# Convolution tiles of a hybrid decoder layer in a wide form, halves added by VectorE

**Profiler page.** One profiled execution on the slowest core, in us unless ns is written; L12 is line 12 of the kernel. 1 busy time (PEld: TensorE's weight loads), 2 busy tenths in 40 slices (PEclk: granted clock), 3 DMA queues, 4 the chain that ended last, 5 costly groups with the idle time before them and its releaser, 6 DMA issues.

```text
span 532.7 us, 8844 instructions
## 1 busy us (share of the span) xinstructions
PE 524.3 (98%) x3085; PEld 459.5 (86%) x3085; DVE 451.7 (85%) x717; ACT 375.5 (70%) x639; POOL 61.8 (12%) x102
## 2 busy tenths in 40 slices
PE   8999999999999999999999999999999999999995
PEld 6998888888889879998888788899888888888894
DVE  6898999999999884878789756679899999999975
ACT  6866777777777574867997864676576776777754
POOL 1002000000000300442632102000000000000015
PEclk9999999999999999999999999999999999999999
DMA  8967556587565546567635244427655676555602
GB/s 261 320 237 243 173 178 219 184 256 237 171 218 179 182 110 215 160 211 278 217 101 216 79 157 160 159 80 222 223 191 170 223 236 217 176 165 175 217 1 80
DMA packets 69975, 99.85 MB, mean 187 GB/s; under 512 B 1941, under 2 KB 55393, under 8 KB 69938
## 3 DMA queue, kind: packets, MB, share of 16 engines
q1 hardware_dynamic: 68336, 94.48, 54.3%
q0 software_dynamic: 1456, 4.59, 2.4%
q10 hardware_dynamic: 146, 0.27, 0.1%
HBM read 98.27 MB, written 1.06 MB: 186 GB/s over the span
## 4 chain that ended last, share of the span: by engine, by line
PE 87%; ACT 5%; DMA 3%; DVE 2%; issue 1%; SPq 1%; POOL 0%; POOLq 0%; DVEq 0%; ACTq 0%
PE bank L2093 22%; PE bank L2122 15%; PE bank L1946 12%; PE bank L2096 11%; PE bank L1948 11%; PE bank L1947 11%; DMA raw<-in_w_in 2%; ACT decay L1110 1%; ACT w_hi L724 1%; PE bank L2202 1%; DMA x<-in_x 1%; ACT xbc L1128 1%; SPq L448 1%; PE bank L2391 1%; DVE w_lo L1286 0%
## 5 line engine op out<-in xcount | busy, mean ns | idle before, releaser
L1286 DVE TENSOR_TENSOR w_lo<-raw,w_hi 128x1024 fp32r<-128x1024 f32 x126 | 153.8, 1224 | 31.6 <-ACT w_hi L724 31.1
L724 ACT ACTIVATE w_hi<-raw 128x1024 fp32r<-128x1024 f32 x126 | 130.4, 1052 | 14.0 <-PE bank L1948 10.2
L2093 PE MATMUL bank<-hT_both,w_hi 128*128 128x512 f32 x512 | 126.8, 390 | 0.0
L2093 PEld LDWEIGHTS bank<-hT_both,w_hi 128*128 128x128 f32 x512 | 95.9, 188 | 21.1
L2096 PEld LDWEIGHTS bank<-hT_both,w_lo 128*128 128x128 f32 x512 | 69.8, 190 | 5.0
L2096 PE MATMUL bank<-hT_both,w_lo 128*128 128x256 f32 x512 | 71.4, 282 | 0.0
L909 ACT ACTIVATE conv_acc<-bank 128x512 f32<-128x512 f32 x64 | 38.4, 600 | 41.8 <-PE bank L2096 41.8
L1946 PE MATMUL bank<-w_hi,hT_both 128*128 128x512 f32 (+1 forms) x176 | 66.0, 375 | 0.8 <-DVE hT_both L1381 0.3
L1946 PE MATMUL bank<-hT_both,w_hi 128*128 128x256 f32 x224 | 63.8, 285 | 0.0
L1948 PE MATMUL bank<-w_hi,hT_both 128*128 128x512 f32 (+1 forms) x176 | 63.6, 361 | 0.0
L1947 PE MATMUL bank<-w_lo,hT_both 128*128 128x512 f32 (+1 forms) x176 | 63.5, 361 | 0.0
(11 more groups left out here) (308 smaller groups left out, 964.7 us busy)
## 6 DMA issues: line engine op xcount, KB each, us to landing
raw<-in_ffn_w SPq DMA_DIRECT2D x54, 1024.0 KB, 5.4
raw<-in_w_in SPq DMA_DIRECT2D x16, 1024.0 KB, 5.7
kv_tok<-in_ffn_w SPq DMA_DIRECT2D x10, 1024.0 KB, 6.1
raw<-in_w_out SPq DMA_DIRECT2D x6, 1024.0 KB, 4.8
x<-in_x SPq DMA_DIRECT2D x4, 256.0 KB, 3.9
kv_tok<-in_ffn_w SPq DMA_DIRECT2D x4, 256.0 KB, 5.1
z_silu<-in_ffn_w SPq DMA_DIRECT2D x4, 256.0 KB, 5.4
norm_w<-cs_heads POOLq DMA_DIRECT2D x2, 512.0 KB, 5.2
```

Of the source, the lines that this page charges most:

```text
L724: act.activation(by_tile(dst) if columns else dst, src, ACT.Copy).then_inc(hi_ready, 1)
L1286: dve.tensor_tensor(lo, src, hi, ALU.subtract).then_inc(half_ready, 1)
L2093: pe.matmul(bank[:, GU_BANK, :], w_cols(slot, k)[0], hT_both[:, k, :, :].rearrange("p j l -> p (j l)"), start=k == 0, stop=k == KD - 1, sk ...
```

**Starting point.**

- median of 3 runs: 533.73 us (533.68 to 534.48)
- profiled execution: 534.6 us, span of its trace 532.7 us
- TensorE (PE) busy: 524.3 us, 98% of the span
- TensorE weight loads (PEld): 459.5 us, 86%
- VectorE (DVE) busy: 451.7 us, 85%
- ScalarE (ACT) busy: 375.5 us, 70%
- GpSimd (POOL) busy: 61.8 us, 12%
- mean granted clock of TensorE: 0.998

**Task.**

```python
D_MODEL, SEQ, CONV_K, D_CONV = 1024, 256, 4, 1536
proj = h @ w_in[l]
q, k, v, z, xBC, dt_raw = jnp.split(proj, SPLIT_POINTS, axis=-1)
...
xBC = jax.nn.silu(causal_depthwise_conv(xBC, conv_w, conv_b))
xs, Bm, Cm = jnp.split(xBC, (D_SSM, D_SSM + G * N), axis=-1)
dt = jax.nn.softplus(dt_raw + dt_bias)
...
a_cs = jnp.cumsum(dt * A, axis=-1)
```

**Patch.** A convolution tile takes the form that the wide up-projections of the feed-forward already have: the high part of the weights meets both parts of the activations in one matmul of 512 columns, and the low part meets the high part of the activations in one of 256. The two halves of the PSUM bank must then be added: ScalarE copies the right half to SBUF (`conv_copy`), VectorE adds the left half to it (`conv_add`), and all four taps read the sum in SBUF. The first tap moves behind ScalarE's rounding of its round. The PSUM bank is free after the addition, no longer after the taps. VectorE's copies of the cumulated decays move from the end to the start of round 13.

```diff
--- before.py
+++ after.py
@@ -151,6 +151,8 @@
         kv_tok = sb("kv_tok", [P, 2, TT, D_ATTN])
         k_tok, v_tok = (kv_tok[:, j, :, :] for j in range(2))
         gu = q_tok[:, 0, :].rearrange("p (j l) -> p j l", j=2)
+        conv_sum = q_tok[:, :, :].rearrange("p t (j l) -> p (t j) l", j=2)
+        conv_cross = k_tok[:, 0, :].rearrange("p (j l) -> p j l", j=2)
         rot_t = v_tok[:, 0, 0:SEQ].rearrange("p (t h r) -> p t h r", t=TT, h=HEADS)
 
         with ExitStack() as mixer:
@@ -299,6 +301,8 @@
         cs_stored = sem("cs_stored")
         cs_loaded = [sem(f"cs_loaded{j}") for j in range(4)]
         tap_ready = sem("tap_ready")
+        conv_copied = sem("conv_copied")
+        conv_summed = sem("conv_summed")
         taps_done = sem("taps_done")
         xbc_ready = sem("xbc_ready")
         cb_done = sem("cb_done")
@@ -1078,15 +1082,22 @@
                     act.wait_ge(half_used, M_CHUNK[c] + 4)
                 act.activation(dst[:, t, :], bank[:, chunk_bank(c) + t, :], func).then_inc(proj_out, 1)
 
+            def conv_copy(j):
+
+                act.wait_ge(half_used, M_CONV + j + 1)
+                if j >= 2:
+                    act.wait_ge(conv_summed, j - 1)
+                act.activation(conv_cross[:, j % 2, :], bank[:, conv_bank(j), SEQ:], ACT.Copy).then_inc(conv_copied, 1)
+
             def first_tap(j):
 
-                act.wait_ge(half_used, M_CONV + j + 1)
+                act.wait_ge(conv_summed, j + 1)
                 if j == 0:
                     act.wait_ge(conv_p_ready, 1)
                 if j >= 4:
                     act.wait_ge(xbc_ready, j - 3)
                 c = CONV_ORDER[j]
-                act.activation(conv_acc[:, j % 4, :], bank[:, conv_bank(j), 0:SEQ], ACT.Identity,
+                act.activation(conv_acc[:, j % 4, :], conv_sum[:, j % 4, :], ACT.Identity,
                                bias=conv_p[:, TAPS, c:c + 1], scale=conv_p[:, TAPS - 1, c:c + 1]).then_inc(tap_ready, 1)
 
             def conv_silu(j):
@@ -1165,7 +1176,7 @@
             act.activation(dtT[:, :], bank[0:DT_ROWS, 7, 0:SEQ], ACT.Identity, bias=bias_col[:, :]).then_inc(dtT_ready, 1)
             for m in range(5, MIX_HALVES):
                 if m < 17:
-                    first_tap(m - 5)
+                    conv_copy(m - 5)
                 if m == 32:
                     for t in range(TT):
                         chunk_out("v", t, ACT.Copy, v_tok)
@@ -1181,6 +1192,8 @@
                     softmax_exp(h + 1)
                 for split in splits(m):
                     mix_hi(split)
+                if m < 17:
+                    first_tap(m - 5)
                 if m == 29:
                     softmax_exp(2)
                 if m == 30:
@@ -1746,6 +1759,12 @@
                 dve.wait_ge(csT_done, 1)
                 dve.tensor_copy(csT[:, :], bank[0:SH, 7, 0:SEQ]).then_inc(csT_ready, 1)
 
+            def conv_add(j):
+
+                dve.wait_ge(conv_copied, j + 1)
+                dve.tensor_tensor(conv_sum[:, j % 4, :], bank[:, conv_bank(j), 0:SEQ], conv_cross[:, j % 2, :],
+                                  ALU.add).then_inc(conv_summed, 1)
+
             def conv_taps(j0):
 
 
@@ -1753,7 +1772,7 @@
                 done = {}
                 for s in (1, 2, 3):
                     for j in (j0, j0 + 1):
-                        acc, u, c = conv_acc[:, j % 4, :], bank[:, conv_bank(j), :], CONV_ORDER[j]
+                        acc, u, c = conv_acc[:, j % 4, :], conv_sum[:, j % 4, :], CONV_ORDER[j]
                         if s > 1:
                             dve.wait_ge(dve_step, done[j])
                         ins = dve.scalar_tensor_tensor(acc[:, s:SEQ], u[:, 0:SEQ - s],
@@ -1859,6 +1878,12 @@
             dve.wait_ge(consts_loaded, 16)
             softplus_argument()
             for m in range(5, MIX_HALVES):
+                if m == 13:
+                    cumsum_out()
+                if m < 17:
+                    if m >= 9:
+                        dve.wait_ge(taps_done, m - 8)
+                    conv_add(m - 5)
                 if m in (24, 28):
                     ssd_add(m // 4 - 6)
                 if m == 28:
@@ -1880,7 +1905,6 @@
                 if m == 7:
                     atanh_argument()
                 if m == 13:
-                    cumsum_out()
                     cumsum_T_out()
                 if 20 <= m < 28 and m != 24:
                     weigh(2 * (m - 20))
@@ -1962,6 +1986,16 @@
                     last = three(dst[:, part], w_cols(slot, k), hT(k, part), k == 0, k == KD - 1)
                 return last
 
+            def wide_columns(slot, dst):
+
+                for k in range(KD):
+                    pe.matmul(dst, w_cols(slot, k)[0], hT_both[:, k, :, :].rearrange("p j l -> p (j l)"),
+                              start=k == 0, stop=k == KD - 1, skip_group_check=True)
+                for k in range(KD):
+                    last = pe.matmul(dst[:, SEQ:], w_cols(slot, k)[1], hT_hi[:, k, :], start=False,
+                                     stop=k == KD - 1, skip_group_check=True)
+                return last
+
             def product(n, j, start, stop):
 
                 lhs, rhs = operands(n, j)
@@ -2089,12 +2123,7 @@
                 pe.wait_ge(half_ready, h + 1)
                 if odd or kind:
                     pe.wait_ge(halves_copied, 2 * wide_tile(n, i, odd) + kind)
-                for k in range(KD):
-                    pe.matmul(bank[:, GU_BANK, :], w_cols(slot, k)[0], hT_both[:, k, :, :].rearrange("p j l -> p (j l)"),
-                              start=k == 0, stop=k == KD - 1, skip_group_check=True)
-                for k in range(KD):
-                    last = pe.matmul(bank[:, GU_BANK, SEQ:], w_cols(slot, k)[1], hT_hi[:, k, :], start=False,
-                                     stop=k == KD - 1, skip_group_check=True)
+                last = wide_columns(slot, bank[:, GU_BANK, :])
                 last.then_inc(up_done if kind else gate_done, 1)
 
             def down_piece(n, i, first, count):
@@ -2256,10 +2285,10 @@
             def conv_half(j):
                 pe.wait_ge(half_ready, MIX_HALF0 + M_CONV + j + 1)
                 if j >= 4:
-                    pe.wait_ge(taps_done, j - 3)
+                    pe.wait_ge(conv_summed, j - 3)
                 if j in (2, 3):
                     pe.wait_ge(proj_out, j - 1)
-                columns_product(mix_half(M_CONV + j)[1], bank[:, conv_bank(j), :]).then_inc(half_used, 1)
+                wide_columns(mix_half(M_CONV + j)[1], bank[:, conv_bank(j), :]).then_inc(half_used, 1)
 
             def cumsum():
 
@@ -2324,9 +2353,9 @@
                 pe.wait_ge(half_ready, MIX_HALF0 + m + 1)
 
                 if m == M_CHUNK["q"]:
-                    pe.wait_ge(taps_done, 10)
+                    pe.wait_ge(conv_summed, 10)
                 if m == M_CHUNK["k"]:
-                    pe.wait_ge(taps_done, 12)
+                    pe.wait_ge(conv_summed, 12)
                 if m == M_CHUNK["z1"]:
                     pe.wait_ge(qkT_ready, 2)
                 if m == M_CHUNK["v"]:
```

**Outcome.** The edit hardly moved the run time (+0.46%).

| | time |
|---|---|
| before | 534.11 us, median of 7 runs (533.68 to 534.63) |
| after | 537.36 us, median of 7 runs (535.47 to 538.40) |
| ratio | 1.0046, 95% interval 1.0034 to 1.0058: slower by 0.46% |
| profiled execution | 538.4 us, span 536.6 us (before 534.6 and 532.7 us) |

The seven runs after lie in two groups: three at 535.5 to 535.7 us with a mean granted clock of 0.997 to 0.999, and four at 537.4 to 538.4 us with 0.995 or 0.996. The profiled execution is of the second group. The ratio is taken over the runs and not from the medians, whose quotient is 1.0061; the median after is the lowest run of the higher group.

What follows compares the result with a forecast made beforehand. The prediction took the ScalarE and VectorE loop, delaying loads through the chain of waits, as the bound: chain 0.8 to 2.2 us later, TensorE's 1.3 us unused, 1.4 us lost, giving 535.1 us, range 533.2 to 536.4 us.

Steps and rivals of the forecast that it cites:

- TensorE gains 0.11 us a tile, 1.3 us in all: Convolution tiles on TensorE: wide form 2.77 us instead of 2.88 us, over twelve tiles; the most the change can return directly.
- A loop of about 6.3 us a pair, so that the two engines fall behind: ScalarE and VectorE's convolution loop: 6.3 us against TensorE's 5.5 us for two wide tiles, up to 0.8 us behind a pair.
- One more microsecond lost at the first pair: First pair of convolution tiles: the first tap now waits behind the taps, putting the two engines about one more us behind.
- TensorE may wait for the decays' copies: The cumulated decays' copies on VectorE follow the late taps too, so TensorE may wait for them; no size given.
- The chain 0.8 to 2.2 us later: Chain of waits from the remainder near the sixth pair (242.34 us), through a load, to ScalarE work at 254.28 us, delayed.
- With that chain 0.8 to 2.2 us later and the 1.3 us of TensorE unused behind it, I expect 1.4 us lost: Whole kernel: the later chain of waits costs 1.4 us while TensorE's 1.3 us gain goes unused; slower had chance 0.57.
- the range: Whole kernel's predicted time, 533.2 to 536.4 us around 535.1 us.

**Why the prediction was right about the direction and too low in the time.**

The main cause of the measured outcome, 0.46% slower, is a loop through two engines that work in order: VectorE's taps, its addition for the next tile, ScalarE's first tap, SiLU, the next copy, the rounding of weights, VectorE's remainder, and the taps again. It takes 6.12 us a pair of tiles where TensorE needs 5.6 us. Of the 3.25 us between the medians, about 1.5 us are this delay and about 1.8 us a fall of TensorE's clock behind it. With copy and addition put in alone, narrow matmuls kept, the kernel took 536.29 us (ratio 1.0045); with the wide matmuls alone, 533.38 us (0.9983); and with everything kept but the first tap made to read PSUM ahead of the addition, so leaving the right half out of that tap, 534.06 us (0.9993).

- **TensorE gains 0.11 us a tile, 1.3 us in all.** Nearly: a wide tile takes 2.79 us instead of 2.88, which is 0.09 us a tile and 1.1 us in all. With the wide matmuls alone the kernel gained about 0.9 us.
- **A loop of about 6.3 us a pair, so that the two engines fall behind.** Right: 6.12 us measured, and ScalarE waits 1.98 us for the addition. Before, the same taps came 5.4 and 5.7 us apart (221.10, 226.48 and 232.19 us).
- **One more microsecond lost at the first pair.** Right: the second pair's taps start at 222.33 us, 1.2 us after the 221.10 us of before, while the first pair's were 0.1 us early (214.79 against 214.91). This is half of the delay: it grows to 2.0 us at the third pair and 2.4 us at the fourth, and is 1.7 us at the fifth.
- **TensorE may wait for the decays' copies.** It does, 0.70 us, and this is not what costs: with those copies put back at the end of their round it waits 2.15 us, and the kernel takes 536.02 us.
- **The chain 0.8 to 2.2 us later.** Right: the load that ends the wait is issued 2.1 us later and ScalarE resumes 1.9 us later, at 256.20 us.
- **The step that failed: "With that chain 0.8 to 2.2 us later and the 1.3 us of TensorE unused behind it, I expect 1.4 us lost."** The sum charged TensorE only the wait and put a fall of its clock at nothing, without a reason. The three runs at the higher mean clock stand at 535.5 to 535.7 us, 1.4 to 1.6 us over the 534.1 us of before, as forecast; that they lie 0.4 to 0.6 us above the forecast 535.1 us is mostly the starting point, 533.73 us from three runs, where seven gave 534.11 us. But in four of seven runs the time was 537.4 us or more, outside the range, and the profiled one shows why: after TensorE's pauses between 262 and 265 us its clock stood at 0.56 and 0.59 until about 268.6 us: eight transposes took 1.81 instead of 0.87 us and matmuls of 512 columns 0.43 instead of 0.23 us each, together 1.8 us more. In that execution the transposes of q, in front of the slow stretch, started 1.9 us later than before (265.02 against 263.13 us in the timelines), and a group of eight transposes behind it about 3.8 us later (292.61 against 288.84 us): delay plus clock. With small matmuls put into those pauses no run of nine exceeded 536.56 us, and the profile showed a clock of 1.00 there.
- **Chance has a part in the median.** Four runs of seven lie in the higher group; with one fewer the median would have been about 535.7 us, inside the range. The sum left out the clock either way.

That the other three executions above 537 us had the same fall is inferred from their times and their mean clocks of 0.995 and 0.996; only one of them was traced, and none of the three below. The mean clock alone is weak evidence: the kernel before also had runs at 0.996 (533.9 to 534.3 us), and the one with the decays' copies put back a run at 0.994 that took 536.08 us.

**What to carry to other kernels.**

When an operation is put between two engines that work in order, write down the whole loop from an instruction back to the same instruction of the next turn, and compare its length with the turn of the engine that is to be served; busy shares of 85% and 71% say nothing of it. A consumer that reads the new result closes the loop, so put what does not need it ahead of the wait. (The run that showed this leaves the right half out of the first tap: it locates the cost and is not a finished kernel.) And where a delay makes TensorE pause, allow for two prices: the wait, and a fall of its clock behind it.

**What the runs showed of the hardware.**

TensorE has two speeds in these traces: a matmul of 512 columns starts 0.23 us after the one before it, or 0.43 us in the slow stretch, where the granted clock went from 1.00 to 0.50 (266 to 268 us), that is from its 2.4 GHz level to its 1.2 GHz level. The Trainium skill, in "TensorE: Matmul & The Clock Gate", Part 1, "What's actually happening", says that the throttled clock is the default and that activity lifts it. In this trace the clock fell behind TensorE's pauses and was at 1.00 again from 269 us on, behind work without a wait. Under "Wait — 56ns, not 53.3ns?" the same page of the Trainium skill gives 426.7 ns from start to start for a matmul of 512 columns at the low level; the trace agrees with 0.43 us. What was not expected is how short the pauses were: from 261 to 265 us no single wait of TensorE was longer than 0.77 us, and it was busy 2.99 of the 4.0 us. Nor does it happen every time: with copy and addition put in alone, the profiled execution had TensorE busy only 2.60 us of the same 4.0 us, with a wait of 1.21 us, and kept a clock of 1.00. Why the clock falls in one execution and not in another stays open.

The Trainium skill says on the same page, under "Architectural detail: the array is 16× 32×32, not 1× 128×128", that ScalarE and VectorE work strictly first in, first out. The trace agrees: in the turn of the loop that begins at 228.45 us, ScalarE stood 1.98 us at the first tap of one tile, which it began at 231.27 us, while the SiLU of an earlier tile, whose taps VectorE had finished before it began the addition at 230.82 us, waited behind it until 231.78 us.
